# A decoder layer on one Trainium2 core: the last twelve V picks shared by TensorE and VectorE by columns, and V gathers issued five for four U

## The chip, the cores and the metric

One core of one Trainium2 chip runs the whole program. The metric is the device time of one execution in microseconds (us). The engines are called by their names or as in the rows: PE is TensorE (PEld its weight loads), DVE is VectorE, ACT is ScalarE, POOL is GpSimd, SP is SyncE, which here only issues DMAs. Without the change the median of three runs is 1750.99 us (1749.41 to 1751.04).

## What is computed

A decoder layer on 256 tokens of width 2048, all in float32: token mixing, a layer norm, then a retrieval of single-neuron experts (PEER), and a second layer norm. The change lies in the PEER part alone. Of 16384 experts each token picks 16 in each of 8 heads, so 128 picks a token:

```
g = softmax(best_s)                       # 16 best keys of each head
a = gelu(einsum('td,thkd->thk', hx, expert_u[e]))
y = einsum('thk,thkd->td', g * a, expert_v[e])
out = layernorm(ALPHA * h + y) * ln2_g + ln2_b
```

`expert_u[e]` and `expert_v[e]` are rows of 8 KB that have to be fetched by index, one U row and one V row for each pick.

## The kernel before, in words

The tokens form two tiles of 128 (tile 0 and tile 1). A **unit** is one head of one tile: units 0 to 7 are tile 0, units 8 to 15 tile 1. A **pick** m (0 to 255) is one of the 16 experts of a unit for all 128 tokens of its tile: m = 16 n + k. So there are 256 U gathers and 256 V gathers, each up to 1 MB, one row for each partition. "U 229" and "V 131" name the gathers by their pick.

**The order of the gathers.** GpSimd issues all of them from one in-order queue, `gather_u` (line 514) and `gather_v` (line 529). U goes to a ring of 8 slots of 8 KB a partition (`u_slot`), V to a ring of 7 (`v_slot`). A loop by hand sets the order: 64 U first, then V m, ahead of which U is issued up to 64 + (m + 1) * 13 // 10. Ahead of V 144 all U that are left are issued. A U gather waits until VectorE has done the dot eight picks back, a V gather until its slot's reader, seven picks back, is through. As the queue is in order, a U gather that waits holds up every V gather behind it.

**Who uses them.** VectorE does a dot for each U pick (`dot`, line 1764: multiply by the token row, with a sum). Every 16 dots a chain of ScalarE (`unit`: exponential, gelu) and VectorE (`gates_of`, line 1767) gives the coefficients of a unit. TensorE adds V picks 0 to 143 (`PE_PICKS`) into PSUM by a diagonal matrix of coefficients, four matmuls of 512 columns a pick (line 976; tile 0 in banks 4 to 7, tile 1 in banks 0 to 3, the switch being at pick 128, `V0_PICKS`). VectorE adds the last 112 V picks (144 to 255) itself into `xh[:, 1, :]`, once all dots are done (`add_row`, line 1799).

**Hot rows.** The last 40 of 128 blocks of V rows are not gathered by units 0 to 13: a gather with a bounds check leaves those rows out. Instead a dense matrix of coefficients is built from the picks of a tile and multiplied with the 40 blocks, which SP loads one by one (line 429) into the U slots when these are free (`RD` = 8 slots). Building it takes `pick_transposes` on TensorE (line 922, needs the coefficients of the tile's units), `picks_out` on ScalarE (line 1306), `hot_rows` on VectorE (line 1778, three operations for 8 tokens, 16 times a tile, between the dots at the picks of `HOT0_AT` and `HOT1_AT`), `dense_rows` on TensorE (line 931, 8 small matmuls) and `dense_out` on ScalarE. Each of these pieces has two buffers, so `hot_rows` of piece b waits for `dense_rows` of piece b - 2. The dense loop (`dense_mm`, line 942) then does four matmuls for tile 0 and, three blocks behind (`LEAD`), four for tile 1; a block's slot is free when tile 1 is through with it.

**The switch of tiles.** At pick 128 TensorE adds the residual of tile 0 (line 963, `t0_part`), ScalarE copies the sum out (`sum0`, line 1358, `part_ok`), and the dense pieces of tile 1 use the banks that this frees.

**The tail.** VectorE adds picks up to 245, takes the statistics of tile 0 from PSUM (line 1851), adds 246 and 247, writes tile 0's output `y0` (lines 1856 and 1859), adds 248 to 252, adds TensorE's sum of tile 1 (line 1863), adds 253 to 255, and then does tile 1's statistics (line 1867) and its output in four pieces of 512 columns (lines 1872 and 1874), each stored by SP.

Of the kernel before, what the change touches and what calls it, by code (L numbers as in the profile page):

```python
# [38 lines left out]
RD = 8  # L39
# [9 lines left out]
HOT0_AT = {180 + 5 * b // 2: b for b in range(NG_T)}  # L49
# [73 lines left out]
def build(nc, x, w_in, cmp_k_pos, cmp_k_w1, cmp_k_b1, cmp_k_w2, cmp_v_pos, cmp_v_w1, cmp_v_b1, cmp_v_w2,  # L123
# [162 lines left out]
    ln2b_sb = at("ln2b_sb", [P, D], F32, oc + 56 * K)  # L286
# [27 lines left out]
        t0_part part_ok pick_mm pick_ok hot_ok dense_mm dense_ok dense_used t0_sum t1_sum final_ok""".split()  # L314
# [127 lines left out]
    def _(pool):  # L442
# [111 lines left out]
        for m in range(EARLY_V, TOPK * NU):  # L554
            while sent < min(TOPK * NU, TOPK * AHEAD + (m + 1) * 13 // 10):
# [10 lines left out]
    def _(pe):  # L566
# [355 lines left out]
        def pick_transposes(t):  # L922
# [69 lines left out]
    @block.scalar
    def _(act):
# [907 lines left out]
```

## Time and profile before

| | |
|---|---|
| median of three runs | 1750.99 us |
| the profiled execution's own time | 1752.67 us |
| its span in the trace | 1750.9 us |
| busy share of the span: PE, DVE, ACT, POOL | 85%, 78%, 22%, 55% |
| mean granted TensorE clock | 0.933 |
| moved by DMA | 615 MB, mean 351 GB/s |

The DMA share is that of the 16 DMA engines' time; at about 1.00 they move some 410 to 430 GB/s here. A row of a timeline gives start, duration, engine, line, operation, tiles and sizes, how many, and in brackets the idle time ahead of it with what ended it.

### The profile page before, as it was taken

The numbers are of one execution on the slowest core, as the hardware profiler recorded it, in microseconds if no ns is written. First come the engines' busy times: TensorE is split into PE (matmuls) and PEld (weight loads), VectorE is DVE, ScalarE is ACT, GpSimd is POOL, SyncE is SP. The second block draws the span as 40 slices with busy tenths as digits, with TensorE's granted clock in tenths as the row PEclk, the third lists the DMA queues.
The fourth block names the chain that finished last, engine by engine and source line by source line (L and its number), as shares of the span: only waits on it lengthen the run. The fifth ranks groups of instructions, "written<-read, shape, count | busy, mean of one in ns | idle before, by whom it ended". The sixth has DMA issues, their size and how long they took to land.

```text
span 1750.9 us, 16867 instructions
## 1 busy us (share of the span) xinstructions
PE 1487.4 (85%) x6164; PEld 931.8 (53%) x6164; DVE 1360.2 (78%) x1915; ACT 380.5 (22%) x822; POOL 967.4 (55%) x591
## 2 busy tenths in 40 slices
PE   8999999999979906887777877888989899999940
PEld 7988999988668702333333333344445644444420
DVE  6666656666897999767868788977876988788798
ACT  5665455564201212101010101020220100000000
POOL 3210000000364677887777767786785887688581
PEclk9999999999989957989998999999999899999975
DMA  9876443466799999999999999999999999999994
GB/s 319 279 262 217 121 145 121 145 203 230 297 380 412 374 424 425 412 425 426 421 424 426 415 425 422 420 426 409 415 427 360 377 414 409 401 404 410 423 428 186
DMA packets 159379, 615.38 MB, mean 351 GB/s; under 512 B 20915, under 2 KB 74255, under 8 KB 96703
## 3 DMA queue, kind: packets, MB, share of 16 engines
q0 software_dynamic: 79232, 485.32, 67.6%
q1 hardware_dynamic: 80064, 128.99, 20.7%
q8 instruction: 48, 0.79, 0.2%
q14 instruction: 35, 0.29, 0.0%
HBM read 683.42 MB, written 2.10 MB: 392 GB/s over the span
## 4 chain that ended last, share of the span: by engine, by line
PE 29%; POOL 19%; DMA 19%; DVE 18%; issue 12%; DVEq 2%; ACT 1%; SPq 0%; POOLq 0%; ACTq 0%
DMA v_slot<-in_expert_v_dram,eid 15%; PE psum_all L587 13%; POOL v_slot L542 11%; DVE u_slot L1764 9%; POOL u_slot L525 9%; PE psum_all L727 4%; DVE xh L1799 4%; PE psum_all L976 3%; DMA u_slot<-in_expert_u_dram,eid 2%; PE psum_all L752 2%; PE psum_all L708 1%; PE psum_all L614 1%; PE psum_all L612 1%; PE psum_all L938 1%; DMA wq_ring<-in_w_query_dram 0%
## 5 line engine op out<-in xcount | busy, mean ns | idle before, releaser
L976 PE MATMUL psum_all<-v_slot,diag 128*128 128x512 f32 x1152 | 557.2, 636 | 154.5 <-DMA v_slot<-in_expert_v_dram,eid 108.9
L1764 DVE SCALAR_TENSOR_TENSOR u_slot<-u_slot,xh 128x2048 f32<-128x2048 f32 x256 | 576.2, 2287 | 91.3 <-DMA u_slot<-in_expert_u_dram,eid 90.0
L525 POOL DMA_INDIRECT u_slot<-in_expert_u_dram,eid x256 | 441.7, 1726 | 302.7 <-DVE u_slot L1764 136.7
L542 POOL DMA_INDIRECT v_slot<-in_expert_v_dram,eid x224 | 424.6, 1895 | 94.5 <-issue 64.7
L976 PEld LDWEIGHTS psum_all<-v_slot,diag 128*128 128x128 f32 x1152 | 224.1, 202 | 464.1 <-issue 255.4
L1799 DVE SCALAR_TENSOR_TENSOR xh<-v_slot,gate,xh 128x2048 f32<-128x2048 f32 x112 | 263.4, 2352 | 53.9 <-DMA v_slot<-in_expert_v_dram,eid 46.3
L1382 DVE TENSOR_TENSOR w_lo<-w_ring,w_hi 128x512 fp32r<-128x512 f32 x240 | 156.6, 688 | 78.3 <-ACT w_hi L1012 75.1
L587 PE MATMUL psum_all<-act_hi,w_hi 128*128 128x256 f32 x640 | 185.2, 289 | 1.1 <-DVE w_lo L1382 1.0
L587 PE MATMUL psum_all<-act_hi,w_lo 128*128 128x256 f32 x640 | 181.1, 283 | 0.0
L587 PE MATMUL psum_all<-act_lo,w_hi 128*128 128x256 f32 x640 | 181.0, 283 | 0.0
L1012 ACT ACTIVATE w_hi<-w_ring 128x512 fp32r<-128x512 f32 x240 | 139.4, 622 | 42.7 <-PE psum_all L587 41.5
L946 PE MATMUL psum_all<-u_slot,dense 128*128 128x512 f32 x320 | 143.4, 592 | 0.0
L752 PE MATMUL psum_all<-hT,wq_ring 128*128 128x258 f32 (+2 forms) x640 | 119.6, 346 | 11.9 <-DMA wq_ring<-in_w_query_dram 11.9
L587 PEld LDWEIGHTS psum_all<-act_hi,w_hi 128*128 128x128 f32 x640 | 122.4, 191 | 13.3 <-issue 4.1
L587 PEld LDWEIGHTS psum_all<-act_lo,w_hi 128*128 128x128 f32 x640 | 122.5, 191 | 2.8 <-issue 0.5
L587 PEld LDWEIGHTS psum_all<-act_hi,w_lo 128*128 128x128 f32 x640 | 122.5, 191 | 0.0
L752 PEld LDWEIGHTS psum_all<-hT,wq_ring 128*128 128x128 f32 x640 | 104.4, 194 | 27.9 <-DMA wq_ring<-in_w_query_dram 12.3
L513 POOL DMA_DIRECT2D skeys<-in_sub_keys_dram x1 | 1.2, 1165 | 198.1 <-PE psum_all L587 198.1
L946 PEld LDWEIGHTS psum_all<-u_slot,dense 128*128 128x128 f32 x320 | 60.8, 190 | 76.5 <-issue 76.5
L946 PE MATMUL psum_all<-u_slot,dense1a 128*128 128x512 f32 x192 | 86.3, 592 | 0.0
L545 POOL DMA_INDIRECT v_slot<-in_expert_v_dram,eid x32 | 64.2, 2005 | 34.2 <-DVEq L1800 26.6
L938 PEld LDWEIGHTS psum_all<-hot,hot 128*128 128x128 f32 (+1 forms) x512 | 65.2, 200 | 19.3 <-issue 13.6
(283 smaller groups left out, 1484.2 us busy)
## 6 DMA issues: line engine op xcount, KB each, us to landing
w_ring<-in_w_in_dram SPq DMA_DIRECT2D x88, 512.0 KB, 4.9
u_slot<-in_expert_v_dram SPq DMA_DIRECT2D x40, 1024.0 KB, 8.8
wo_ring<-in_w_out_dram SPq DMA_DIRECT2D x32, 512.0 KB, 5.0
wq_ring<-in_w_query_dram SPq DMA_DIRECT2D x32, 512.0 KB, 8.9
w_ring<-in_cmp_k_w_dram POOLq DMA_DIRECT2D x16, 512.0 KB, 5.7
w_ring<-in_cmp_v_w_dram POOLq DMA_DIRECT2D x16, 512.0 KB, 4.4
u_slot<-in_expert_u_dram,eid POOLq DMA_INDIRECT x256, 19.2
v_slot<-in_expert_v_dram,eid POOLq DMA_INDIRECT x256, 18.2
```

The source lines that it names most:

```text
L525: nc.gpsimd.indirect_dma_start(out=u_slot[m % RU][:, :], out_offset=None, in_=expert_u[0], in_offset=bass.IndirectOffsetOnAxis(ap=eid[:, n ...
L542: nc.gpsimd.indirect_dma_start(out=v_slot[m % RV][:, :], out_offset=None, in_=expert_v[0], in_offset=src, bounds_check=ROWS - 1, oob_is_er ...
L587: ins = nc.tensor.matmul(o, st, mv, start=(k == 0 and b == 0 and i == 0), stop=(k == KC - 1 and i == 2), skip_group_check=True)
L727: ins = nc.tensor.matmul(bank[acc + b][:, :], st[:, k, half], mv[:, n % RING, :], start=(i == 0 and m == 0), stop=(i == KC - 1 and m == 2))
L752: ins = nc.tensor.matmul(bank[QBANK[h % 2] + c][:, cols], wq_ring[j % 2][:, k // 4, k % 4, 256 * (h % 2) + 128 * c:256 * (h % 2) + 128 * c ...
L938: ins = nc.tensor.matmul(bank[4 * t + g % 2][:, FD * i:FD * i + FD], hot2[0:n, g % 2, i, :], hot1[0:n, g % 2, i, :], start=True, stop=True ...
L946: ins = nc.tensor.matmul(bank[(4 if t == 0 else 0) + q][:, :], src, u_slot[f % RD][:, 512 * q:512 * q + 512], start=False, stop=(f == FD - 1))
L976: ins = nc.tensor.matmul(bank[(4 if n < PH else 0) + q][:, :], diag[:, n % 2, k, :], v_slot[m % RV][:, 512 * q:512 * q + 512], start=(m in ...
L1012: nc.scalar.activation(w_hi[:, n % RING, :], raw_item(n), ACT.Copy).then_inc(S["hi_done"], 1)
L1382: V.tensor_tensor(w_lo[:, n % RING, :], raw_item(n), w_hi[:, n % RING, :].bitcast(F32), ALU.subtract).then_inc(S["lo_done"], 1)
L1764: V.scalar_tensor_tensor(u_slot[m % RU][:, :], u_slot[m % RU][:, :], 1.0, xh[:, n // PH, :], ALU.mult, ALU.mult, accum_out=u_dot[:, n, k:k ...
L1799: V.scalar_tensor_tensor(xh[:, 1, :], v_slot[m % RV][:, :], gate[:, n, k:k + 1], xh[:, 1, :], ALU.mult, ALU.add)
```

## The change

1. **V against U.** U is issued up to 64 + (m + 1) * 5 // 4 ahead of V m, where it was 13 // 10. The hot pieces of tile 0 are built from U pick 178 on, where it was 180.
2. **Tile 1's picks.** They are transposed ahead of pick 130, where it was ahead of pick 126, into bank 6 (freed by the copy of tile 0's sum), where it was bank 3. The first dense piece of tile 1 stands ahead of pick 133, where it was 132. ScalarE copies tile 0's sum ahead of unit 13's exponential and gelu, where it was behind them. TensorE no longer waits for `pick_ok` at pick 128.
3. **The last twelve V picks** (244 to 255, `SPLIT`) are shared by columns. VectorE adds the right 1024 columns (`add_right`). TensorE, after its dense loop, waits until VectorE has added pick 243, adds the left half of `xh` through an identity matrix into banks 0 and 1, and then two matmuls for each pick. ScalarE builds the twelve diagonals. A V slot is now free when both are through (`v_dve`, `v_left`), which concerns V 251 to 255. VectorE takes the left half's statistics and output from PSUM.
4. **Room.** The row `ln2b` moves to the eighth U slot, so the ring of dense blocks has 7 slots (`RD` = 7), and the two rows wait until all dots are done.

```diff
-RD = 8
+RD = 7
+SPLIT = TOPK * NU - 12
+HALF = D // 2
-HOT0_AT = {180 + 5 * b // 2: b for b in range(NG_T)}
+HOT0_AT = {178 + 5 * b // 2: b for b in range(NG_T)}
-    ln2b_sb = at("ln2b_sb", [P, D], F32, oc + 56 * K)
+    ln2b_sb = at("ln2b_sb", [P, D], F32, u_home[7])
...
+        sp.wait_ge(S["dots_done"], TOPK * NU)
...
             if m >= PE_PICKS + RV:
                 pool.wait_ge(S["v_dve"], m - RV - PE_PICKS + 1)
+                if m - RV >= SPLIT:
+                    pool.wait_ge(S["v_left"], m - RV - SPLIT + 1)
...
-            while sent < min(TOPK * NU, TOPK * AHEAD + (m + 1) * 13 // 10):
+            while sent < min(TOPK * NU, TOPK * AHEAD + (m + 1) * 5 // 4):
...
-                                       start=False, stop=(f == FD - 1))
+                                       start=False, stop=(f == FD - 1 and (t == 0 or q >= 2)))
...
                 pe.wait_ge(S["dense_ok"], NG_T)
-                pe.wait_ge(S["pick_ok"], 2)
-            if m == V0_PICKS - 2:
+            if m == V0_PICKS + 2:
+                pe.wait_ge(S["part_ok"], 1)
                 pick_transposes(1)
-            if m >= V0_PICKS + 4:
-                if m == V0_PICKS + 4:
-                    pe.wait_ge(S["part_ok"], 1)
-                dense_rows(1, m - V0_PICKS - 4)
+            if m >= V0_PICKS + 5:
+                dense_rows(1, m - V0_PICKS - 5)
...
+        pe.wait_ge(S["v_dve"], SPLIT - PE_PICKS)
+        for q in range(2):
+            nc.tensor.matmul(bank[q][:, :], ident[:, :], xh[:, 1, 512 * q:512 * q + 512], start=False, stop=False)
+        pe.wait_ge(S["diag_ok"], NU)
+        for m in range(SPLIT, TOPK * NU):
+            pe.wait_ge(s_v[m % RV], 16 * (m // RV + 1))
+            for q in range(2):
+                ins = nc.tensor.matmul(bank[q][:, :], diag[:, 1, m % TOPK, :], v_slot[m % RV][:, 512 * q:512 * q + 512],
+                                       start=False, stop=(m == TOPK * NU - 1))
+                if m == TOPK * NU - 1:
+                    ins.then_inc(S["t1_left"], 1)
+            if m < TOPK * NU - 1:
+                ins.then_inc(S["v_left"], 1)
...
-        unit(13)
-        picks_out(1)
         act.wait_ge(S["t0_part"], 1)
         for q in range(4):
             ins = nc.scalar.activation(sum0[:, 512 * q:512 * q + 512], bank[4 + q][:, :], ACT.Copy)
         ins.then_inc(S["part_ok"], 1)
+        unit(13)
+        picks_out(1)
...
+        act.wait_ge(S["coef_ok"], NU)
+        act.wait_ge(S["dense_used"], 1)
+        for k in range(SPLIT % TOPK, TOPK):
+            ins = nc.scalar.activation(diag[:, 1, k, :], ident[:, :], ACT.Copy, scale=gate[:, NU - 1, k:k + 1])
+        ins.then_inc(S["diag_ok"], NU - PH - 1)
...
+        def add_right(m):
+            n, k = divmod(m, TOPK)
+            dve.wait_ge(s_v[m % RV], 16 * (m // RV + 1))
+            V.scalar_tensor_tensor(xh[:, 1, HALF:D], v_slot[m % RV][:, HALF:D], gate[:, n, k:k + 1], xh[:, 1, HALF:D],
+                                   ALU.mult, ALU.add)
+            dve.drain().then_inc(S["v_dve"], 1)
...
-                dve.wait_ge(S["t1_sum"], 4)
-                V.tensor_tensor(xh[:, 1, :], xh[:, 1, :], psum_all[:, 0:4, :].rearrange("p a b -> p (a b)"), ALU.add)
+                dve.wait_ge(S["t1_sum"], 2)
+                V.tensor_tensor(xh[:, 1, HALF:D], xh[:, 1, HALF:D], psum_all[:, 2:4, :].rearrange("p a b -> p (a b)"), ALU.add)
...
-        for q in range(4):
-            V.bn_stats(l2st[:, 1, q, :], xh[:, 1, 512 * q:512 * q + 512])
+        for q in (2, 3, 0, 1):
+            if q < 2:
+                dve.wait_ge(S["t1_left"], q + 1)
+            V.bn_stats(l2st[:, 1, q, :], xh[:, 1, 512 * q:512 * q + 512] if q >= 2 else bank[q][:, :])
```

**How the order moves on GpSimd**, around U 229 to U 232. U 229 is in `u_slot5`, U 232 in `u_slot0`; V 131 is in `v_slot5`, V 132 in `v_slot6`; the number behind the slot's is only the allocation's. Before, from U 229 to V 131:

```order
L525 DMA u_slot5_149<-in_expert_u_dram,eid_121 128x2048 [waits dots_done]
L542 DMA v_slot1_153<-in_expert_v_dram,eid_121 128x2048 [waits v_used]
L525 DMA u_slot6_150<-in_expert_u_dram,eid_121 128x2048 [waits dots_done]
L542 DMA v_slot2_154<-in_expert_v_dram,eid_121 128x2048 [waits v_used]
L525 DMA u_slot7_151<-in_expert_u_dram,eid_121 128x2048 [waits dots_done]
L525 DMA u_slot0_144<-in_expert_u_dram,eid_121 128x2048 [waits dots_done]
L542 DMA v_slot3_155<-in_expert_v_dram,eid_121 128x2048 [waits v_used]
L525 DMA u_slot1_145<-in_expert_u_dram,eid_121 128x2048 [waits dots_done]
L542 DMA v_slot4_156<-in_expert_v_dram,eid_121 128x2048 [waits v_used]
L525 DMA u_slot2_146<-in_expert_u_dram,eid_121 128x2048 [waits dots_done]
L542 DMA v_slot5_157<-in_expert_v_dram,eid_121 128x2048 [waits v_used]
```

Now, from U 228 to U 232:

```order
L528 DMA u_slot4_148<-in_expert_u_dram,eid_121 128x2048 [waits dots_done]
L547 DMA v_slot5_157<-in_expert_v_dram,eid_121 128x2048 [waits v_used]
L528 DMA u_slot5_149<-in_expert_u_dram,eid_121 128x2048 [waits dots_done]
L547 DMA v_slot6_158<-in_expert_v_dram,eid_121 128x2048 [waits v_used]
L528 DMA u_slot6_150<-in_expert_u_dram,eid_121 128x2048 [waits dots_done]
L547 DMA v_slot0_152<-in_expert_v_dram,eid_121 128x2048 [waits v_used]
L528 DMA u_slot7_151<-in_expert_u_dram,eid_121 128x2048 [waits dots_done]
L547 DMA v_slot1_153<-in_expert_v_dram,eid_121 128x2048 [waits v_used]
L528 DMA u_slot0_144<-in_expert_u_dram,eid_121 128x2048 [waits dots_done]
```

V 131 was five places behind U 232; V 132 is now five places ahead of it. Both lists reach V 144 at the same place of the queue, with 12 U gathers ahead of it in one piece where it was 5.

**On TensorE**, around the switch of tiles. `xh,ident_a` is the residual of tile 0 (the switch, ahead of pick 128), `ident,b_id` and `ident,b_val` are the transposes of the picks. Before, from pick 125 to pick 129:

```order
L976 MATMUL psum_all<-v_slot6_158,diag_159 128x512 [waits s_v6]
L976 MATMUL psum_all<-v_slot6_158,diag_159 128x512 x3
L928 MATMUL psum_all<-ident_163,b_id_123 96x128 [waits coef_ok]
L928 MATMUL psum_all<-ident_163,b_id_123 96x128
L928 MATMUL psum_all<-ident_163,b_val_122 96x128
L976 MATMUL psum_all<-v_slot0_152,diag_159 128x512 [waits s_v0]
L976 MATMUL psum_all<-v_slot0_152,diag_159 128x512 x3
L976 MATMUL psum_all<-v_slot1_153,diag_159 128x512 [waits s_v1]
L976 MATMUL psum_all<-v_slot1_153,diag_159 128x512 x3
L963 MATMUL psum_all<-xh_55,ident_a_164 128x512 [waits diag_ok]
L963 MATMUL psum_all<-xh_55,ident_a_164 128x512 x3
L976 MATMUL psum_all<-v_slot2_154,diag_159 128x512 [waits s_v2,pick_ok,dense_ok]
```

Now, from pick 127 to pick 129 and the transposes:

```order
L979 MATMUL psum_all<-v_slot1_153,diag_159 128x512 [waits s_v1]
L979 MATMUL psum_all<-v_slot1_153,diag_159 128x512 x3
L968 MATMUL psum_all<-xh_55,ident_a_164 128x512 [waits diag_ok]
L968 MATMUL psum_all<-xh_55,ident_a_164 128x512 x3
L979 MATMUL psum_all<-v_slot2_154,diag_159 128x512 [waits s_v2,dense_ok]
L979 MATMUL psum_all<-v_slot2_154,diag_159 128x512 x3
L979 MATMUL psum_all<-v_slot3_155,diag_159 128x512 [waits s_v3]
L979 MATMUL psum_all<-v_slot3_155,diag_159 128x512 x3
L933 MATMUL psum_all<-ident_163,b_id_123 96x128 [waits coef_ok,part_ok]
```

The transposes, which wait for unit 13's coefficients (`coef_ok`), have gone from ahead of pick 126 to ahead of pick 130, and pick 128 no longer waits for `pick_ok`.

**On TensorE at the end of the program.** Before, the list ends with the matmuls of the last dense block. Now, from the last three dense blocks of tile 1 on:

```order
L951 MATMUL psum_all<-u_slot2_146,dense1b_141 128x512 x4
L951 MATMUL psum_all<-u_slot3_147,dense1b_141 128x512 x4
L951 MATMUL psum_all<-u_slot4_148,dense1b_141 128x512 x4
L995 MATMUL psum_all<-xh_55,ident_163 128x512 [waits v_dve]
L995 MATMUL psum_all<-xh_55,ident_163 128x512
L1000 MATMUL psum_all<-v_slot6_158,diag_159 128x512 [waits s_v6,diag_ok]
L1000 MATMUL psum_all<-v_slot6_158,diag_159 128x512
L1000 MATMUL psum_all<-v_slot0_152,diag_159 128x512 [waits s_v0]
```

The rows with `v_dve` and `diag_ok` are new; ten more picks of two matmuls follow.

## Rows read from the trace of the kernel before

**Rows 1.** The page, part 2: DMA busy share in 40 slices of the span.

```profile
DMA  9876443466799999999999999999999999999994
```

**Rows 2.** Windows: busy us (count) of PE, PEld, DVE, ACT, POOL; then PEclk, DMA share, GB/s.

```profile
1280.00:1325.00 45.00, 39.38 (x104) 17.65 (x104) 24.37 (x27) 8.92 (x18) 30.40 (x20) 1.00 1.01 425
...
1325.00:1345.00 20.00, 19.28 (x77) 11.35 (x76) 16.83 (x20) 1.50 (x6) 11.23 (x7) 0.91 0.87 337
...
1345.00:1390.00 45.00, 44.73 (x217) 29.13 (x215) 43.14 (x52) 5.99 (x20) 38.40 (x18) 1.00 0.94 356
...
1700.00:1725.00 25.00, 0.00 (x0) 0.00 (x0) 23.51 (x16) 0.29 (x1) 11.13 (x6) 0.50 0.96 387
```

**Rows 3.** Timeline of VectorE: tile 1's third hot build; its idle time stands in brackets.

```profile
1323.48 0.49 DVE L1787 TENSOR_TENSOR hot<-iota_row,pickT 96x320 f32<-96x320 f32 x1 [14.53 <-PE psum_all L938]
```

**Rows 4.** Timeline of GpSimd: gathers U 229, U 241 and V 144.

```profile
1275.23 2.47 POOL L525 DMA_INDIRECT u_slot<-in_expert_u_dram,eid  x1 [0.30 <-PE psum_all L976]
...
1328.14 0.94 POOL L525 DMA_INDIRECT u_slot<-in_expert_u_dram,eid  x1 [11.95 <-DVE u_slot L1764]
...
1388.04 1.30 POOL L542 DMA_INDIRECT v_slot<-in_expert_v_dram,eid  x1 [0.30 <-issue]
```

**Rows 5.** Timeline of TensorE: the first dense piece of tile 1.

```profile
1321.57 1.88 PE L938 MATMUL psum_all<-hot,hot 96*128 96x40 f32 x16
```

**Rows 6.** DMA between 1410 and 1640 us: software queue (packets, MB), then V gathers issued.

```profile
q0 software_dynamic: 11358, 57.81, 61.9%
...
v_slot<-in_expert_v_dram,eid POOLq DMA_INDIRECT x81, 16.3
```

**Rows 7.** Timeline of VectorE: the tail.

```profile
1658.88 44.35 DVE L1799 SCALAR_TENSOR_TENSOR xh<-v_slot,gate,xh 128x2048 f32<-128x2048 f32 x18 [1.96 <-DMA v_slot<-in_expert_v_dram,eid]
...
1703.35 2.49 DVE L1851 BATCH_NORM_STATS2 l2st<-psum_all 128x6 f32<-128x512 f32 x4
...
1706.54 4.82 DVE L1799 SCALAR_TENSOR_TENSOR xh<-v_slot,gate,xh 128x2048 f32<-128x2048 f32 x2 [0.35 <-issue]
...
1711.80 2.35 DVE L1856 SCALAR_TENSOR_TENSOR y<-psum_all,l2mv,ln2g_sb 128x2048 f32<-128x2048 f32 x1
...
1716.50 12.22 DVE L1799 SCALAR_TENSOR_TENSOR xh<-v_slot,gate,xh 128x2048 f32<-128x2048 f32 x5
...
1728.84 2.29 DVE L1863 TENSOR_TENSOR xh<-xh,psum_all 128x2048 f32<-128x2048 f32 x1
...
1738.62 2.47 DVE L1867 BATCH_NORM_STATS2 l2st<-xh 128x6 f32<-128x512 f32 x4
...
1742.07 0.75 DVE L1872 SCALAR_TENSOR_TENSOR xh<-xh,l2mv,ln2g_sb 128x512 f32<-128x512 f32 x1
...
1747.37 0.75 DVE L1874 SCALAR_TENSOR_TENSOR xh<-xh,l2rs,ln2b_sb 128x512 f32<-128x512 f32 x1
```

**Rows 8.** Timeline of GpSimd: the last gather; then v_slot's times to landing after 1695 us.

```profile
1719.38 2.75 POOL L545 DMA_INDIRECT v_slot<-in_expert_v_dram,eid  x1 [5.95 <-DVEq L1800]
...
DMA to landing us min/median/max: 8.8/13.4/13.4
```

**Rows 9.** Timeline of TensorE: the end of the dense loop.

```profile
1667.14 3.60 PE L946 MATMUL psum_all<-u_slot,dense 128*128 128x512 f32 x8
...
1670.57 13.90 PE L946 MATMUL psum_all<-u_slot,dense1b 128*128 128x512 f32 x32
```

**Rows 10.** Windows around TensorE's stops and starts, columns as in rows 2.

```profile
1305.00:1325.00 20.00, 16.81 (x50) 7.81 (x49) 5.33 (x6) 3.76 (x10) 9.36 (x7) 1.00 1.01 425
...
1688.00:1692.00 4.00, 0.00 (x0) 0.00 (x0) 3.76 (x3) 0.00 (x0) 3.40 (x2) 0.50 1.02 430
...
1404.00:1408.00 4.00, 3.86 (x5) 1.78 (x6) 4.00 (x5) 0.09 (x1) 4.00 (x1) 0.50 1.03 428
...
1408.00:1412.00 4.00, 4.00 (x10) 1.76 (x10) 3.92 (x4) 1.50 (x2) 3.69 (x2) 0.98 1.01 420
```

**Rows 11.** Line 429, loads of dense rows: time to landing.

```profile
DMA to landing us min/median/max: 8.2/8.8/18.1
```

More of the change, by code:

```diff
@@ L313, in build @@
         ids_ok exp_ok dots_done gelu_ok coef_ok diag_ok v_used v_dve eps2_ok var2_ok std2_ok
-        t0_part part_ok pick_mm pick_ok hot_ok dense_mm dense_ok dense_used t0_sum t1_sum final_ok""".split()
+        t0_part part_ok v_left pick_mm pick_ok hot_ok dense_mm dense_ok dense_used t0_sum t1_sum t1_left final_ok""".split()
     S = {n: nc.alloc_semaphore(n) for n in names}
@@ L927, in pick_transposes @@
             for i, src in enumerate((b_id[:, 0, units, :], b_id[:, 1, units, :], b_val[:, units, :])):
-                ins = nc.tensor.transpose(bank[2 + t][0:n, P * i:P * i + P], src.rearrange("p n k -> p (n k)"), ident[:, :])
+                ins = nc.tensor.transpose(bank[(2, 6)[t]][0:n, P * i:P * i + P], src.rearrange("p n k -> p (n k)"), ident[:, :])
             ins.then_inc(S["pick_mm"], 1)
@@ L946, in dense_mm @@
                 ins = nc.tensor.matmul(bank[(4 if t == 0 else 0) + q][:, :], src, u_slot[f % RD][:, 512 * q:512 * q + 512],
-                                       start=False, stop=(f == FD - 1))
-                if f == FD - 1:
+                                       start=False, stop=(f == FD - 1 and (t == 0 or q >= 2)))
+                if f == FD - 1 and (t == 0 or q >= 2):
                     ins.then_inc(S[("t0_sum", "t1_sum")[t]], 1)
@@ L978, in _ @@
             ins.then_inc(S["v_used"], 1)
-        for b in range(TOPK - 4, NG_T):
+        for b in range(TOPK - 5, NG_T):
             dense_rows(1, b)
@@ L1308, in picks_out @@
             n = PICKS[t]
-            nc.scalar.activation(pickT[0:n, t, :, :].rearrange("p a t -> p (a t)"), bank[2 + t][0:n, 0:3 * P], ACT.Copy
+            nc.scalar.activation(pickT[0:n, t, :, :].rearrange("p a t -> p (a t)"), bank[(2, 6)[t]][0:n, 0:3 * P], ACT.Copy
                                  ).then_inc(S["pick_ok"], 1)
@@ L1861, in _ @@
             if m == TOPK * NU - 3:
-                dve.wait_ge(S["t1_sum"], 4)
-                V.tensor_tensor(xh[:, 1, :], xh[:, 1, :], psum_all[:, 0:4, :].rearrange("p a b -> p (a b)"), ALU.add)
+                dve.wait_ge(S["t1_sum"], 2)
+                V.tensor_tensor(xh[:, 1, HALF:D], xh[:, 1, HALF:D], psum_all[:, 2:4, :].rearrange("p a b -> p (a b)"), ALU.add)
                 dve.drain()
-            add_row(m)
-        for q in range(4):
-            V.bn_stats(l2st[:, 1, q, :], xh[:, 1, 512 * q:512 * q + 512])
+            if m < SPLIT:
+                add_row(m)
+            else:
+                add_right(m)
+        for q in (2, 3, 0, 1):
+            if q < 2:
+                dve.wait_ge(S["t1_left"], q + 1)
+            V.bn_stats(l2st[:, 1, q, :], xh[:, 1, 512 * q:512 * q + 512] if q >= 2 else bank[q][:, :])
         stats_of(1)
@@ L1871, in _ @@
             cols = slice(512 * q, 512 * q + 512)
-            V.scalar_tensor_tensor(xh[:, 1, cols], xh[:, 1, cols], l2mv[:, 1, 0:1], ln2g_sb[:, cols], ALU.subtract, ALU.mult)
+            V.scalar_tensor_tensor(xh[:, 1, cols], xh[:, 1, cols] if q >= 2 else bank[q][:, :], l2mv[:, 1, 0:1],
+                                   ln2g_sb[:, cols], ALU.subtract, ALU.mult)
             dve.drain()
```

## The prediction

> **What bounds the kernel now.** I read the page's slices first: from about a third of the span on, the DMA share is 9 tenths or more in nearly every slice [rows 1], so most of this program lasts as long as its bytes, and an edit pays only where the transfers thin out. The windows show two such places [rows 2]. The first is 1325 to 1390 us: 337 and 356 GB/s, where the 45 us ahead ran at 425. At 425 that stretch would have taken 20 x 337/425 + 45 x 356/425 = 53.6 us, so 11.4 us are lost. The second is the end.
>
> *The middle.* VectorE sat idle for 14.53 us ahead of tile 1's third hot build and was released by TensorE's dense piece [rows 3], which began at 1321.57 [rows 5]. That piece is queued behind pick 131 on TensorE. While VectorE sat there, no dot ended, so U 241 waited 11.95 us for a slot [rows 4], and all gathers behind it with it. The DMA engines lived on what was in flight until about 1325, then thinned out [rows 2]. From 1345 on VectorE is busy 43.14 of 45 us and GpSimd takes 45/18 = 2.5 us a gather [rows 2].
>
> *The end.* From 1658.88 VectorE adds 18 picks without a pause, 2.47 us each; these are 228 to 245. After that stand tile 0's statistics, two picks, tile 0's output, five picks, TensorE's sum, three picks, and the statistics that end at 1738.62 + 2.47 = 1741.09 [rows 7]. V 255 goes out at 1719.38 and lands 8.8 us on (the shortest time to landing there), at 1728.2 [rows 8]. So VectorE is 10.4 us behind the data at its last add, while TensorE has been idle since 1684.5 [rows 9].
>
> **Part 1, V five for four U, and the moved transposes.** In the new order V 132, behind which the first dense piece now stands, goes out five places ahead of U 232, where V 131 was five places behind it. Ten places at 2.5 us are 25 us, more than the 14.53 us that VectorE stood. So this wait should go. What is late next: TensorE's transposes wait at pick 130 for unit 13's coefficients, which need dot 226; U 226 now goes out one place ahead of V 130, so both sides come in step, and a few us there are covered by what is in flight.
>
> The price is read at V 144, which keeps its place in the queue. U 229 goes out at 1275.23 and V 144 at 1388.04, 44 places and 112.8 us later [rows 4]. Now U 229 stands five V gathers further back. A V gather of these units carries 57.81/81 = 0.714 MB [rows 6], so at 425 GB/s the five take 8.4 us: U 229 at 1283.6. From there 39 places are left to V 144. At GpSimd's 2.5 us they take 97.5 us: V 144 at 1381.1, **6.9 us earlier**. At full DMA rate nothing of the 11.4 us would be lost: that is the upper bound. The lower bound is 0: the stall moves to another wait of the same length. I take 7, since from 1345 on GpSimd's pace is what the rows show, and 12 U gathers now stand in one piece ahead of V 144, each behind a dot. All that follows V 144 up to the tail runs at a DMA share of about 1.0 and shifts as a whole.
>
> [...]
>
> The other edits of this part cost nothing here. The copy of tile 0's sum ahead of unit 13 swaps two ScalarE jobs, and ScalarE is busy 8.92 of 45 us [rows 2]. The hot pieces of tile 0 come two dots earlier, from the same VectorE time. Were these covers gone, VectorE would wait at dot 226; see the rivals.
>
> **Part 2, the last twelve picks.** I lay out the tail at its old place and take the 7 us off at the end. VectorE reaches pick 244 at 1658.88 + 16 x 2.47 = 1698.4. A half-width add: 512 columns take 0.75 us and 2048 take 2.35 [rows 7], so 1024 take 1.28, with 0.12 between adds 1.4. VectorE then: two adds, 1701.2; statistics of tile 0 (1703.35 to 1706.54, 3.2), 1704.4; two adds, 1707.2; tile 0's output with the wait ahead of it (1711.4 to 1716.5, 5.1), 1712.3; pick 248, 1713.7; four more, 1719.3; half of TensorE's sum, 1720.7 [rows 7].
>
> TensorE: four matmuls take 1670.57 - 1667.14 = 3.43 us at full clock [rows 9], so a pick's two take 1.72, at half clock 3.43. It stopped at 1684.5, and the granted clock is 0.50 from 1688 on [rows 10]. When it had work again at 1404, it was busy 3.86 of the 4 us to 1408 at 0.50, and stood at 0.98 from 1408 on [rows 10]. So: identity 1698.4 to 1701.8 at half clock, pick 244 partly so, 248 done at about 1712. That is ahead of VectorE's 1713.7, so V 255 goes out at about 1714 and not 1719.4. Then it has to land. Earliest 1714 + 8.8 = 1722.7. Latest the old 1728.2. The DMA engines moved 387 of 425 GB/s from 1700 to 1725 [rows 2], so a full rate gains 25 x (1 - 387/425) = 2.2 us: 1728.2 - 2.2 = **1726**, which I take.
>
> After it: VectorE's half add and two statistics from SBUF (1.4 + 1.24), 1728.6; TensorE's two matmuls end at 1727.7, under that; two statistics from PSUM, 1729.9. The old end of statistics was 1741.09: **11.2 us earlier**, 14.5 or 9.0 with the landing at its bounds. What follows (roots, eight operations, stores) is unchanged; half its input comes from PSUM, and 2048 columns took 2.35 us from PSUM and from SBUF alike [rows 7]. The twelve diagonals on ScalarE and `ln2b`'s new place lie more than 200 us ahead of their use: nothing.
>
> **Part 3, seven slots for dense blocks.** A block's load goes out when block f - 7 is through on tile 1, in iteration f - 4, so three iterations of 6.87 us = 20.6 us are left for it; the slowest load took 18.1 us, the median one 8.8 [rows 11]. Cost 0, and above 0 only past 20.6.
>
> **Sum.** 7 + 11 = 18 us. Against the profiled execution's own 1752.67 (span 1750.9) that is 1734.7; the median of the runs stands 1.7 us below it, so for the median **1733 us**. From the bounds alone: 11.4 + 14.5 gives 1725, 0 + 9 gives 1742.
>
> **The rivals.**
> - *The middle's stall moves.* At dot 226 VectorE waits for unit 13, on ScalarE behind the copy of tile 0's sum, which waits for TensorE at pick 128. Were TensorE 10 us or more behind its V data there, VectorE would stand and U would stop again. Against it: TensorE is busy 39.38 of 45 us, so it is not behind for long [rows 2]. The middle gives 0 or loses up to 3: 1740 to 1743. Chance 0.15.
> - *TensorE stays at half clock in the tail.* Its work there is bursts of 1.72 us with waits for data between. Then 26 matmuls at 1.72 us from 1698.4 end at 1743.1, statistics 1743.8, 2.7 us later than before: 1751 - 7 + 2.7 = 1747. For it: the stop of over 10 us ahead. Against it: from 1305 to 1325 TensorE worked 16.81 of 20 us with a pause at nearly every pick, and the clock stayed at 1.00 [rows 10]. Chance 0.08. The Trainium skill, "TensorE: Matmul & The Clock Gate" (section "HAM oscillation — how this bites in real kernels"), describes a kernel whose clock falls again at every wait for data. By that rule the tail would go this rival's way; rows 10 show the other.
> - *The smaller ring starves TensorE: slower.* If loads take longer than 20.6 us, an iteration lasts a third of a load, 33 times over. TensorE enters the split picks late and needs 26 x 0.86 = 22.4 us for them. The end is the old one when the dense loop ends at 1741.1 - 1.2 - 22.4 = 1717.5, or 1724.5 with the middle's 7: 40 us later than 1684.5, so at iterations of 8.08 us, loads of 24.2 us. At loads of 25 us it is 33 x (8.33 - 8.08) = 8 us slower: 1759. Against it: no load of 40 took over 18.1 [rows 11]. Chance 0.04.
> - *The change does less than it says.* V and U both only share one full DMA, and V 255 lands no earlier than before. Then 0 + 9, 1742. Chance 0.08.
>
> **How the numbers follow.** The forecast has the other 0.65. Its own range is 1727 to 1739. Faster by over 0.2% (3.5 us, about what a measurement of this kernel can tell from none) are the forecast, the stalled middle, the small gain and part of the half clock; same is the rest of the half clock and a stalled middle with it. The range reaches from the bounds' 1725 to 1746, which leaves out the starved ring, most of the half clock, and little of the rest.
>
> **What would show it.** Right: the 14.53 us idle of VectorE is gone; V 144 goes out near 1381; the 1325 to 1390 windows lie above 380 GB/s; the tail has twelve 1024-column adds, V 255 lands before VectorE waits for it, and the last two statistics follow TensorE within 1 us. Wrong: a new wait of VectorE near dot 226; TensorE pairs of 3.4 us up to the end with the clock at 0.50; or TensorE waiting for loads in the dense loop.

## The result and the profile after

The changed kernel takes **1743.04 us** (median of 12 runs), the kernel before in the same session 1752.71 (12 runs): ratio 0.9946, 95% interval 0.9935 to 0.9957, that is 9.5 us less (7.5 to 11.4). The forecast was 18 us less. The profiled execution of the changed kernel took 1741.31 us (span 1739.3), so against before's 1750.9 the span is 11.6 us shorter; the working below goes by these two traces.

VectorE's waits between 1240 and 1420 us, before and after (total us, times, longest), from the view of waits. Before:

```profile
DVE hot L1787 <- PE psum_all L938: 23.0, 7, 14.5
DVE u_slot L1764 <- DMA u_slot<-in_expert_u_dram,eid: 6.9, 7, 2.0
DVE b_val L1773 <- ACT u_dot L1276: 1.2, 1, 1.2
```

After:

```profile
DVE u_slot L1785 <- DMA u_slot<-in_expert_u_dram,eid: 26.7, 23, 2.6
DVE xh L1820 <- DMA v_slot<-in_expert_v_dram,eid: 2.4, 2, 1.7
DVE b_val L1794 <- ACT u_dot L1292: 0.3, 1, 0.3
```

The 14.53 us stop of [rows 3] is gone, and with it every wait for TensorE. But VectorE now waits 26.7 us for U data instead of 6.9: with more V ahead of it each U gather goes out later. (The code's `(m + 1) * 5 // 4` is five U for four V, where it was thirteen for ten; the title's "V gathers issued five for four U", the prediction and two of the expectations below have it the other way round.) Of 31.1 us of waits ahead of the last dot (23.0 + 6.9 + 1.2), 27.0 are left.

The windows show where the transfers thin out now (columns as in [rows 2]). After:

```profile
1325.00:1345.00 20.00, 19.02 (x76) 11.17 (x76) 18.38 (x21) 1.50 (x6) 17.25 (x10) 0.91 1.01 425
1345.00:1390.00 45.00, 38.58 (x171) 26.53 (x169) 41.31 (x48) 5.17 (x17) 20.39 (x13) 0.85 0.90 349
1390.00:1410.00 20.00, 16.06 (x46) 10.79 (x47) 19.64 (x21) 1.53 (x7) 16.57 (x5) 0.57 1.01 424
1410.00:1440.00 30.00, 30.00 (x71) 13.26 (x71) 26.56 (x12) 0.00 (x0) 21.78 (x12) 1.00 0.93 358
1700.00:1725.00 25.00, 21.03 (x41) 8.26 (x41) 19.25 (x17) 0.29 (x1) 6.35 (x5) 0.85 0.90 355
```

Before, the one of these that [rows 2] does not have and that matters:

```profile
1410.00:1440.00 30.00, 30.00 (x71) 13.30 (x70) 25.24 (x11) 0.26 (x1) 22.33 (x12) 1.00 1.01 420
```

From 1325 to 1345 the changed kernel is ahead by 20 x (425 - 337)/425 = 4.1 us of bytes. From 1345 to 1390 it loses 0.7 (349 for 356). From 1410 to 1440 it loses 30 x (420 - 358)/425 = 4.4: a hole that was not there before. GpSimd's timeline shows its start; the gathers are the last U, V 144, V 150, V 151 and V 154:

```profile
1380.79 1.24 POOL L528 DMA_INDIRECT u_slot<-in_expert_u_dram,eid  x1 [0.30 <-issue]
1382.34 2.52 POOL L547 DMA_INDIRECT v_slot<-in_expert_v_dram,eid  x1 [0.30 <-issue]
...
1397.54 10.25 POOL L547 DMA_INDIRECT v_slot<-in_expert_v_dram,eid  x1 [0.30 <-issue]
1410.17 2.53 POOL L547 DMA_INDIRECT v_slot<-in_expert_v_dram,eid  x1 [2.39 <-DVEq L1821]
...
1421.48 1.00 POOL L547 DMA_INDIRECT v_slot<-in_expert_v_dram,eid  x1 [5.00 <-DVEq L1821]
```

V 144 goes out at 1382.34 and not at 1388.04 [rows 4], 5.7 us earlier. V 151, seven places on, needs the slot that VectorE's first add frees, and VectorE adds only behind its last dot, which ends where the scale of tile 1's sum begins:

```profile
1405.70 1.22 DVE L1872 TENSOR_SCALAR xh<-xh 128x2048 f32<-128x2048 f32 x1
```

Before, that row stood at 1408.63, 2.9 us later. That is what the middle gave.

The tail, timeline of VectorE (pick 244, picks 248 to 252, picks 253 to 255, and the statistics):

```profile
1695.33 1.28 DVE L1827 SCALAR_TENSOR_TENSOR xh<-v_slot,gate,xh 128x1024 f32<-128x1024 f32 x1
...
1709.94 5.49 DVE L1827 SCALAR_TENSOR_TENSOR xh<-v_slot,gate,xh 128x1024 f32<-128x1024 f32 x4
1716.66 1.28 DVE L1827 SCALAR_TENSOR_TENSOR xh<-v_slot,gate,xh 128x1024 f32<-128x1024 f32 x1 [1.23 <-DMA v_slot<-in_expert_v_dram,eid]
...
1720.64 1.28 DVE L1827 SCALAR_TENSOR_TENSOR xh<-v_slot,gate,xh 128x1024 f32<-128x1024 f32 x1 [1.36 <-DMA v_slot<-in_expert_v_dram,eid]
1723.08 1.28 DVE L1827 SCALAR_TENSOR_TENSOR xh<-v_slot,gate,xh 128x1024 f32<-128x1024 f32 x1 [1.15 <-DMA v_slot<-in_expert_v_dram,eid]
1725.53 1.28 DVE L1827 SCALAR_TENSOR_TENSOR xh<-v_slot,gate,xh 128x1024 f32<-128x1024 f32 x1 [1.16 <-DMA v_slot<-in_expert_v_dram,eid]
1726.93 1.29 DVE L1901 BATCH_NORM_STATS2 l2st<-xh 128x6 f32<-128x512 f32 x2
1728.13 1.28 DVE L1901 BATCH_NORM_STATS2 l2st<-psum_all 128x6 f32<-128x512 f32 x2
```

From pick 244 to the end of the statistics it is 34.1 us, where it was 1741.09 - 1698.4 = 42.7 [rows 7]: 8.6 us less. VectorE has turned from the last to finish into one that waits: the last three adds stand 2.45 us apart, each behind its landing. Two rows of the other engines bear on that. GpSimd's gathers V 251 and V 255:

```profile
1702.54 1.68 POOL L550 DMA_INDIRECT v_slot<-in_expert_v_dram,eid  x1 [5.11 <-PE psum_all L1000]
...
1711.76 1.68 POOL L550 DMA_INDIRECT v_slot<-in_expert_v_dram,eid  x1 [3.12 <-DVEq L1829]
```

And SyncE's store of tile 0's output, 1 MB, between them:

```profile
1710.05 0.35 SPq L437 DMA_DIRECT2D out_dram<-y  x1
```

2.9 and 0.2 (pick 244 follows the scale 0.2 us sooner) and 8.6 make 11.7; the spans differ by 11.6.

### The profile page after: what moved, and what is told of

Same layout as the page of the kernel before. It is cut to its first block, busy times and chain, and to the rows that moved or that the text cites. A ratio compares the mean times of both kernels' runs of the same rounds, so it can differ in the third digit from the quotient of the medians.

```text
span 1739.3 us, 16991 instructions
## 1 busy us (share of the span) xinstructions
PE 1532.7 (88%) x6216; PEld 953.9 (55%) x6216; DVE 1346.8 (77%) x1915; ACT 383.9 (22%) x834; POOL 968.2 (56%) x591
## 4 chain that ended last, share of the span: by engine, by line
PE 29%; POOL 23%; DVE 16%; DMA 16%; issue 14%; DVEq 2%; ACT 1%; SPq 0%; POOLq 0%; ACTq 0%
PE psum_all L592 14%; POOL v_slot L547 12%; DMA v_slot<-in_expert_v_dram,eid 11%; POOL u_slot L528 10%; DVE u_slot L1785 9%; PE psum_all L732 4%; DMA u_slot<-in_expert_u_dram,eid 4%; PE psum_all L979 3%; DVE xh L1820 2%; PE psum_all L757 1%; PE psum_all L713 1%; PE psum_all L619 1%; PE psum_all L617 1%; POOL v_slot L550 1%; PE psum_all L679 0%
## 5 line engine op out<-in xcount | busy, mean ns | idle before, releaser
L979 PE MATMUL psum_all<-v_slot,diag 128*128 128x512 f32 x1152 | 565.8, 645 | 129.3 <-DMA v_slot<-in_expert_v_dram,eid 82.6
L528 POOL DMA_INDIRECT u_slot<-in_expert_u_dram,eid x256 | 452.4, 1767 | 287.8 <-DVE u_slot L1785 115.2
L547 POOL DMA_INDIRECT v_slot<-in_expert_v_dram,eid x224 | 422.5, 1886 | 92.8 <-issue 64.6
L979 PEld LDWEIGHTS psum_all<-v_slot,diag 128*128 128x128 f32 x1152 | 229.0, 205 | 443.4 <-issue 262.6
L1820 DVE SCALAR_TENSOR_TENSOR xh<-v_slot,gate,xh 128x2048 f32<-128x2048 f32 x100 | 235.2, 2352 | 52.3 <-DMA v_slot<-in_expert_v_dram,eid 45.9
L1028 ACT ACTIVATE w_hi<-w_ring 128x512 fp32r<-128x512 f32 x240 | 139.5, 622 | 42.7 <-PE psum_all L592 42.6
L592 PEld LDWEIGHTS psum_all<-act_hi,w_hi 128*128 128x128 f32 x640 | 122.9, 192 | 13.3 <-issue 4.0
L1292 ACT ACTIVATE u_dot<-u_dot 128x16 f32<-128x16 f32 x16 | 3.5, 216 | 355.4 <-DVE u_slot L1785 355.3
```

The lines of the kernel that those rows point to most:

```text
L528: nc.gpsimd.indirect_dma_start(out=u_slot[m % RU][:, :], out_offset=None, in_=expert_u[0], in_offset=bass.IndirectOffsetOnAxis(ap=eid[:, n ...
L547: nc.gpsimd.indirect_dma_start(out=v_slot[m % RV][:, :], out_offset=None, in_=expert_v[0], in_offset=src, bounds_check=ROWS - 1, oob_is_er ...
L592: ins = nc.tensor.matmul(o, st, mv, start=(k == 0 and b == 0 and i == 0), stop=(k == KC - 1 and i == 2), skip_group_check=True)
L979: ins = nc.tensor.matmul(bank[(4 if n < PH else 0) + q][:, :], diag[:, n % 2, k, :], v_slot[m % RV][:, 512 * q:512 * q + 512], start=(m in ...
L1028: nc.scalar.activation(w_hi[:, n % RING, :], raw_item(n), ACT.Copy).then_inc(S["hi_done"], 1)
L1820: V.scalar_tensor_tensor(xh[:, 1, :], v_slot[m % RV][:, :], gate[:, n, k:k + 1], xh[:, 1, :], ALU.mult, ALU.add)
```

## The experiments

Three questions: whether the two halves add, what gave back the middle's lead, and what held the tail. All times are against the kernel before; the changed kernel stands at 0.9946.

**The middle alone, with eight and with seven slots; the tail alone.** The first is the kernel before with the new ratio, transposes, places and order on ScalarE; the second has in addition

```diff
-RD = 8
+RD = 7
```

and the third is the changed kernel with the middle's edits taken back.

> The kernel before with the middle alone: five V for four U, tile 1's transposes two picks into unit 0, the dense rows and hot pieces placed to suit; ring of eight, old tail. My theory (bytes): the 14.53 us wait of VectorE goes, V 144 goes out 5 to 7 us earlier, but the DMA then thins out between 1350 and 1390 while the last twelve U stand in one piece ahead of V 144, so VectorE reaches pick 244 and the end only 3.1 us earlier (2 to 4). Rival (the ring): V 144's lead is kept in full and it is the ring of seven that gave it back in the changed kernel: 5.7 to 7 us faster than before.

> The middle alone as in the kernel ahead of it, but with seven slots for dense blocks. My theory (bytes): the same time as with eight slots within 1 us, since no dense block is waited for. Rival (the ring): 2.6 us or more slower than with eight slots, so about 3 us faster than before.

> The kernel before with the tail alone: the last twelve picks split by columns, seven slots for dense blocks, ln2b moved; 13 V for ten U and the old transposes. My theory (bytes): the two gains add, so 8.6 us faster than before (7.5 to 9.5), with the 14.53 us wait of VectorE still there. Rival (the ring eats part of the gain): about 6 us faster. Rival (the forecast's term for the tail was right, and it is the shift of the middle that cost it some): 11 us faster.

Measured: middle alone 0.9986 (0.9977 to 0.9995), 2.4 us; with seven slots 0.9988 (0.9979 to 0.9997), 2.1 us; tail alone 0.9960 (0.9946 to 0.9973), 7.0 us, half a microsecond under the range that I expected. The halves add: 2.4 + 7.0 = 9.4. Seven slots cost nothing that can be told, so the ring is out as a cause. The middle, for which I had forecast 7, is worth 2 to 3. In the trace of the middle alone V 144 goes out at 1382.06 and the last dot ends at 1405.42, much as in the changed kernel.

**V 144 to 150 among the last U.** If the U in one piece were the trouble, V among them should help:

```diff
-            if m == PE_PICKS:
+            if m == PE_PICKS + RV:
```

> The changed kernel with V 144 to 150 issued among the last twelve U at the same five to four, and the rest of the U in one piece only after that. My theory (bytes): the U in one piece, each behind a dot, is what thins out the DMA from 1350 to 1390 (339 GB/s); with V among them it stays near 400 GB/s or above and the end comes 3 to 6 us earlier than in the changed kernel (before minus 13 to 16). Rival (GpSimd's pace beside a busy VectorE sets it, whichever gather it issues): no change against the changed kernel (before minus 9.5), the same 340 GB/s.

Measured: 0.9999 (0.9989 to 1.0008), so the whole gain is gone, 9.3 us. A miss of both theories, and the most telling run. GpSimd's timeline: last U gather, then V 151.

```profile
1387.53 2.46 POOL L528 DMA_INDIRECT u_slot<-in_expert_u_dram,eid  x1 [0.30 <-issue]
1423.84 2.54 POOL L547 DMA_INDIRECT v_slot<-in_expert_v_dram,eid  x1 [33.86 <-DVEq L1821]
```

The windows of the same kernel:

```profile
1390.00:1410.00 20.00, 12.22 (x41) 9.32 (x41) 11.91 (x13) 1.50 (x6) 0.00 (x0) 0.50 0.92 379
1410.00:1440.00 30.00, 30.00 (x71) 13.36 (x70) 25.20 (x15) 0.21 (x1) 12.57 (x6) 0.99 0.63 229
```

The V gathers that went out earlier held up the U gathers behind them (six of them waited for a pick of TensorE, 17.7 us in all), the last dot ended at 1419.36, 13.7 us later, and GpSimd stood 33.86 us with all seven V slots full. So V's lead bought nothing past its seven slots here, and the time went with the last dot.

**Less work for VectorE ahead of the last dot.** The middle operation of tile 1's last twelve hot builds is left out:

```diff
-            V.tensor_tensor(hot2[0:n, g % 2, :, :], iota_key[0:n, :]...
+            if t == 0 or b < 4:
+                V.tensor_tensor(hot2[0:n, g % 2, :, :], iota_key[0:n, :]...
```

> The changed kernel without the middle operation (128x1024 compare, 1.22 us and 0.07 behind it) of tile 1's last twelve hot builds, so VectorE has 12 x 1.29 = 15.5 us less to do ahead of its last dot; the sum of tile 1 is not the reference's. My theory now (VectorE's dots): a gather of U waits for a dot, V 151 for VectorE's first add behind the last dot, so VectorE's chain sets the middle; with 15.5 us less the DMA stays near 425 GB/s from 1350 to 1390, the dots end 5 to 9 us earlier than in the changed kernel (1405.70), and so does the run: before minus 14 to 18. Rival (V 144's place in GpSimd's queue): only V 144 goes out earlier, the run gains under 2 us on the changed kernel: before minus 9 to 11.

Measured: 0.9930 (0.9916 to 0.9944), 12.3 us, between the two and not clearly apart from the changed kernel. The trace decides against the first. VectorE's waits between 1240 and 1420:

```profile
DVE u_slot L1785 <- DMA u_slot<-in_expert_u_dram,eid: 39.0, 29, 2.6
```

Of the 15.5 us that VectorE was spared, 12.3 came back as waits for U data (26.7 to 39.0), and the last dot ended at 1406.76. This execution was 2.5 us later than the changed kernel's ahead of the first operation left out (a dot at 1331.77 for one at 1329.30), so some 1.4 us were won by the last dot, not 5 to 9. VectorE's work is not what holds the last dot, or not alone. Its last three dots show the other side:

```profile
1394.73 2.29 DVE L1785 SCALAR_TENSOR_TENSOR u_slot<-u_slot,xh 128x2048 f32<-128x2048 f32 x1 [0.63 <-DMA u_slot<-in_expert_u_dram,eid]
1399.62 2.29 DVE L1785 SCALAR_TENSOR_TENSOR u_slot<-u_slot,xh 128x2048 f32<-128x2048 f32 x1 [2.59 <-DMA u_slot<-in_expert_u_dram,eid]
1404.54 2.29 DVE L1785 SCALAR_TENSOR_TENSOR u_slot<-u_slot,xh 128x2048 f32<-128x2048 f32 x1 [2.62 <-DMA u_slot<-in_expert_u_dram,eid]
```

The last U gather had gone out at 1380.29. V 144 to 150 and the first dense blocks, whose slots the dots free from 1382 on, were under way with it.

**Two U places back.** The same step from the other side:

```diff
-            while sent < min(TOPK * NU, TOPK * AHEAD + (m + 1) * 5 // 4):
+            while sent < min(TOPK * NU, TOPK * AHEAD + (m + 1) * 19 // 15):
```

> The changed kernel with 19 U for 15 V instead of five for four (V 132 then stands just behind U 231 and not two places ahead). Theory (VectorE's dots): VectorE waits 26.7 us for U data in the changed kernel because U is pushed back; with U two places earlier there some 3 us of that go, at the price of a short wait of VectorE on TensorE's first dense piece: the run 1 to 3 us faster than the changed kernel. Rival (V's lead is what pays): V 132 later by two places, the wait on TensorE comes back by some 5 us, the run 1 to 3 us slower than the changed kernel.

Measured: 0.9936 (0.9923 to 0.9948), 11.2 us; 1.7 less than the changed kernel, with intervals that overlap; the rival's 1 to 3 us slower lies outside this one. In the trace the last U goes out at 1376.45 (1380.79 in the changed kernel) and the last dot ends at 1404.04, 1.7 earlier. The stretch from 1345 to 1390 is nearly full, the hole behind the dots deeper:

```profile
1345.00:1390.00 45.00, 38.67 (x181) 27.71 (x180) 43.18 (x52) 5.49 (x18) 37.60 (x19) 0.85 1.00 413
...
1410.00:1440.00 30.00, 30.00 (x71) 13.30 (x70) 27.17 (x12) 0.00 (x0) 21.59 (x11) 1.00 0.88 333
```

V 151 waits 11.08 us there. The lead that bytes had won by 1390 is lost again by 1440, all but what the last dot moved. VectorE's waits for U data fell from 26.7 to 17.5 us, but a new one came:

```profile
DVE g_inv L1791 <- issue: 9.4, 1, 9.4
```

The view names no releaser, but the timelines do. TensorE's residual at pick 128 starts at 1291.41, ScalarE's copy of tile 0's sum behind it at 1295.04, unit 13's exponential ends at 1298.92, and VectorE goes on at 1298.95, at dot 226. This is the place of the prediction's first rival. In the changed kernel that copy starts at 1289.05, and VectorE waits 0.3 us there.

**What the traces have in common.** Over the traces of all fourteen kernels, from the end of the last dot to the start of pick 244:

| kernel | V 144 out | last dot ends | pick 244 | between |
|---|---|---|---|---|
| before | 1388.04 | 1408.63 | 1698.4 | 289.8 |
| changed | 1382.34 | 1405.70 | 1695.33 | 289.6 |
| middle alone | 1382.06 | 1405.42 | 1694.9 | 289.5 |
| 19 to 15 | 1378.00 | 1404.04 | 1693.60 | 289.6 |
| lighter hot builds | 1383.47 | 1406.76 | 1696.53 | 289.8 |

The other nine lie between 289.3 and 291.3, but for V among the last U (285.9). From V 144 to pick 244 these five differ by 5.2 us (310.4 to 315.6). Among kernels with the same middle the last dot itself varies by 2.4 us from one profiled execution to the next (1405.40 to 1407.80 in five; 1403.99 to 1405.48 in the three with 19 to 15), so a middle worth 2 to 3 us is all that can be said. From 1440 to 1695 the DMA share is 1.00 to 1.01 before and after. So I read it thus: at the last dot no more than V 144 to 150 of VectorE's picks are out in any kernel, and from there much the same bytes are left to move. No run tests this reading by itself.

**A clock that does not start low.** Fourteen matmuls of zeros into the same bank ahead of the split picks:

```diff
+        pe.wait_ge(S["diag_ok"], NU)
+        for i in range(14):
+            nc.tensor.matmul(bank[0][:, :], diag[:, 1, 0, :], diag[:, 1, 4:8, :]..., start=False, stop=False)
         pe.wait_ge(S["v_dve"], SPLIT - PE_PICKS)
```

> The changed kernel with 14 matmuls of zeros on TensorE ahead of the split picks, so that it does not stand idle for 12.79 us before them. If TensorE's clock of 0.50 at the start of the split is what holds V 251 (its gather waited 5.11 us): clock 1.00 from the identity on, that wait under 2 us, the end 2 to 3 us earlier than in the changed kernel. If the last gathers are paced by the DMA in any case: the wait goes, but the last picks land as before and the run gains under 1 us.

Measured: 0.9943 (0.9927 to 0.9959), no difference that can be told. The clock is as intended. Windows of the changed kernel, then of this one:

```profile
1695.00:1700.00 5.00, 4.71 (x6) 2.12 (x7) 3.84 (x5) 0.00 (x0) 2.12 (x2) 0.50 1.01 428
...
1720.00:1725.00 5.00, 4.34 (x6) 2.01 (x7) 2.57 (x2) 0.00 (x0) 0.00 (x0) 0.54 0.50 211
```

```profile
1695.00:1700.00 5.00, 5.00 (x13) 2.14 (x12) 3.96 (x5) 0.00 (x0) 2.25 (x3) 1.00 1.01 426
...
1720.00:1725.00 5.00, 4.08 (x10) 1.45 (x9) 2.68 (x3) 0.00 (x0) 0.00 (x0) 1.00 0.19 79
```

V 251's gather waits 2.44 us and not 5.11, and the tail is 33.1 us long, not 34.1. But the tail alone, whose split starts at a clock of 0.50 as well, has 33.0 too: the second expectation holds.

**Tile 0's store behind the last gather.**

```diff
         sp.wait_ge(S["final_ok"], 1)
+        sp.wait_ge(s_v[(TOPK * NU - 1) % RV], 16 * ((TOPK * NU - 1) // RV + 1))
         sp.dma_start(out_v[:, 0, :], y0[:, :]).then_inc(S["s_out"], 16)
```

> The changed kernel with tile 0's store (1 MB) held until V 255 has landed. If the store shares the DMA with the last V gathers: 1 MB at 425 GB/s is 2.5 us, the last adds come 2 us earlier, and the end too as long as the store (9.9 us to landing) is through before the last store of tile 1; up to 2 us faster. If not: the same, or slower by what the store then adds behind tile 1's.

> The kernel before with tile 0's store held until V 255 has landed. There VectorE was 10.4 us behind the data at its last add, so if the late store pays only where the last landing sets the end: the same time as before within 1.5 us. If it pays for another reason: some 4 us faster here too.

Measured: 0.9920 (0.9906 to 0.9935), 14.0 us, 4.5 less than the changed kernel, with intervals that just meet; in the kernel before, the same edit gives 0.9992 (0.9980 to 1.0003), 1.4 us, which can't be told from none. VectorE's timeline in the first:

```profile
1711.79 6.89 DVE L1828 SCALAR_TENSOR_TENSOR xh<-v_slot,gate,xh 128x1024 f32<-128x1024 f32 x5
1718.80 1.22 DVE L1893 TENSOR_TENSOR xh<-xh,psum_all 128x1024 f32<-128x1024 f32 x1
1720.11 2.69 DVE L1828 SCALAR_TENSOR_TENSOR xh<-v_slot,gate,xh 128x1024 f32<-128x1024 f32 x2
1723.92 1.28 DVE L1828 SCALAR_TENSOR_TENSOR xh<-v_slot,gate,xh 128x1024 f32<-128x1024 f32 x1 [1.12 <-DMA v_slot<-in_expert_v_dram,eid]
```

Of the last eight adds one waits for data, where it was four, and the tail is 30.6 us, in this and in the three kernels below alike, where the split without the late store has 33.0 to 34.1 in six traces. The store's 1 MB is 2.5 us at 425 GB/s, about what came back in the traces (2.4 to 3.5); the timed runs show more, 4.5, and leave room for 2.5.

**Together.** 19 to 15 with the late store; the zeros added; and nine to seven (`(m + 1) * 9 // 7`) with the late store.

> The changed kernel with 19 U for 15 V and tile 0's store held until V 255 has landed. If the two gains are separate (1.7 us and 4.5 us on the changed kernel): before minus 15 to 16. If the DMA has the same bytes to move behind the turnover and both only shift the same shortfall: before minus 14, as with the late store alone.

> The same with 14 matmuls of zeros on TensorE ahead of the split picks. If the half clock at the start of the split still holds a gather (4.62 us in the kernel with the late store): 1 to 2 us faster than the kernel ahead of it. If the DMA, full now up to the last gathers, sets the end: within 0.5 us of it.

> The same with nine U for seven V and without the zeros. If U's order by five to four was too slow only and V's lead does not matter: at least as fast as with 19 to 15. If V 132 must be there when VectorE comes to tile 1's third hot build: V 132 goes out another three places later, VectorE waits for TensorE's first dense piece again, and the run is 1 to 3 us slower than with 19 to 15.

Measured: **0.9911** (0.9899 to 0.9924), 15.6 us less than before (13.3 to 17.7), the lowest of all, but not clearly apart from the late store alone, and wide enough for both expectations; with the zeros 0.9924 (0.9912 to 0.9937), no gain; nine to seven 0.9942 (0.9926 to 0.9957), some 5 us slower than 19 to 15. With nine to seven VectorE's waits between 1240 and 1420 begin:

```profile
DVE g_inv L1792 <- ACT b_val L1288: 14.1, 1, 14.1
DVE hot L1809 <- PE psum_all L944: 8.9, 2, 6.1
DVE u_slot L1786 <- DMA u_slot<-in_expert_u_dram,eid: 3.8, 4, 2.0
```

U data is there (3.8 us of waits), but VectorE waits for TensorE's first dense piece again (8.9), and longer at dot 226 for unit 13 behind the copy of tile 0's sum (14.1); the last dot ends at 1410.76. So V's lead has a use, the one that the change was read for: it keeps TensorE ahead of VectorE. At 19 to 15 part of that is gone, at nine to seven more, and the run is slower.

## Why the prediction was half right

The direction held, and the stop went as forecast. The step from the middle's lead to the end failed, and the tail's landing was mis-sized: 7 + 11.2 us forecast, 3.1 + 8.6 found in the traces (2.4 + 7.0 in the timed runs of the halves).

- *The stop of 14.53 us goes.* Right. U 229 was forecast for 1283.6 and went out at 1283.83, V 144 for 1381.1 and 1382.34: the price read at V 144 was right too (5.7 for 6.9).
- *"All that follows V 144 up to the tail runs at a DMA share of about 1.0 and shifts as a whole."* **This step failed.** From 1410 to 1440 the share fell to 0.93 and the rate to 358 GB/s. Pick 244 keeps its distance to the end of the last dot, not to V 144, and the last dot came 2.9 us earlier only. The working counted the 8.4 us by which five V gathers delay U 229, but followed them along GpSimd's queue to V 144; along VectorE it is 19.8 us more of waiting for U data, which eats most of the 23.0 us that TensorE's waits had cost. Also missed: of the 1325 to 1390 windows, forecast above 380, the first came out at 425, the second at 349.
- *VectorE's tail.* Its own work was priced well: from pick 244 through half of TensorE's sum it took 21.8 us without its waits for data (22.3 forecast), and with the store out of the way the whole tail is 30.6 us (31.5 forecast). In the changed kernel it is 34.1, and the 2.6 us between are in the landing of V 255, **the mis-sized term**: it went out 16.4 us after pick 244 (15.6 forecast), and its add began 13.8 us later, when it had landed (12 forecast). VectorE waited 1.16 us for it, where the sign of being right was that it would not wait. The landing was carried over from a tail in which VectorE was behind the data (by 10.4 us at the end of its last add, about 8 at its start); there the store cost nothing that can be told, as the run with the old tail shows, and I priced it at nothing without naming that cover.
- *TensorE.* Identity at half clock as worked out (3.78 us for 3.4; clock 0.50 from 1695 to 1700, 0.93 from 1700 to 1705). The rival in which it stays there did not come. The Trainium skill, "TensorE: Matmul & The Clock Gate" (section "HAM oscillation — how this bites in real kernels"), describes a clock that falls again at waits for data; the changed kernel's trace agrees for a few microseconds (0.54 from 1720 to 1725, behind a wait of 2.16 us ahead of 1716.68). In the kernel with the zeros waits of up to 2.00 us left it at 1.00, and that run shows no gain from it.
- *Seven slots, diagonals, `ln2b`: nothing.* Right, shown for the slots (2.1 against 2.4 us); slowest load 14.8 us, median 8.8.
- *Two last statistics behind TensorE.* Right: TensorE's last matmul ends at about 1728.0, the statistics from PSUM start at 1728.13.
- *The rivals.* "The change does less than it says" gave 1742 and is nearest in time. Its second half came true: V 255's add begins 30.2 us behind pick 244, where it had landed 29.8 us behind it before (as the prediction reads it), and the tail gave 8.6 for its 9. Its first did not wholly: the middle gave 2.9, not 0. "The middle's stall moves" did not come in the changed kernel, but with later V it did, at the place that it names: 9.4 us with 19 to 15, 14.1 with nine to seven. So that the copy ahead of unit 13 cost nothing hangs on this ratio.

What stays open: why the last dot comes no earlier than about 1404 in any trace. In the changed kernel VectorE's last wait for U data ends at 1359.38, and its own work fills the 46 us to the last dot; with lighter work or earlier U its last dots wait for landings, 5.8 and 2.6 us. No run moved both. The hole from 1410 to 1440 is read from GpSimd's waits in the traces; no run filled it.

## What to carry to other kernels

Where two streams share one queue and one set of engines, price a reordering at the last operation that the next stage waits for (here the last dot), and count the slots: a lead larger than the free slots is given back as a wait. When an edit turns the slowest engine into one that waits for data, everything else that moves bytes in that stretch, a store above all, loses its cover and gets a price. Look for the ratio of two interleaved streams from both sides: too few V made VectorE wait for TensorE, too many made it wait for U.

## What was not expected of the hardware

A gather of GpSimd that takes 2.2 to 2.5 us beside adds of 2.47 us took 10.25 us (V 150 in the changed kernel) beside four dots of 2.28 us without a pause: the row at 1397.54 ends at 1407.79, 0.87 us behind the scale that follows the last dot. The kernel before has the same: V 149, 10.25 us from 1400.47, 0.87 us behind the scale's end. The Trainium skill, "SBUF — State Buffer" (section "Who interferes with whom"), says that a VectorE instruction with two SBUF inputs, as the dot is, contends with a GpSimd instruction that reads SBUF. The rows fit that; no run here shows that the port is the cause.

A wait of TensorE of 2.16 us ahead of 1716.68 was followed by a granted clock of 0.54 in the changed kernel, and one of 2.00 us ahead of 1719.05 in the kernel with the zeros was not; what TensorE did before that differed in both, so the runs don't tell which mattered.
